# Output matrices end at tile 156, the context is turned inside the last two panels, and the loop takes all gate panels

## The diff under test

The output matrices are spread over tiles 36 to 156. The constants of the context's unit (`fu`) are made after tile 164, the sums of squares after tile 175, and one of the eight turns follows each of tiles 180 to 187. Panel 12 is no longer run ahead of the loop: the loop has all four gate panels, with two or three tiles in six of every seven steps. The corner block's write and the context's load are issued ahead of the last panels' results. The first two input matrices, which had places of their own and were built in panel 12, take the loop's places and are built behind tile 192. `turn` and `square` are the same as before.

```diff
-TILES_FIRST, TILES_B, TILE_M2A = 24, 36, 166
-U_TILES = 8
-G_TILES = {1 + 9 * p + s: (16 * (N_PRE + 1 + p) + 2 * s, 16 * (N_PRE + 1 + p) + 2 * s + 2) for p in range(3) for s in range(8)}
-GATE_OUT = {9 + 9 * p: N_PRE + 1 + p for p in range(3)}
+TILES_FIRST, TILES_B, TILES_CL, TILE_M2A = 24, 36, 156, 152
+FU_AFTER, SS_AFTER, U_AFTER = 164, 175, 180
+G_SPLIT = (0, 3, 6, 9, 12, 14, 16)
+G_TILES = {7 * p + s: (16 * (N_PRE + p) + G_SPLIT[s], 16 * (N_PRE + p) + G_SPLIT[s + 1]) for p in range(4) for s in range(6)}
+GATE_OUT = {7 * p + 6: N_PRE + p for p in range(4)}
...
-    return TILES_B + -(-(16 * N_PRE - TILES_B) * part // 96)
+    return TILES_B + -(-(TILES_CL - TILES_B) * part // 96)
...
 # GpSimd, behind the rows of ctx
+            while 16 * sent + 20 < KK_AFTER[15]:
+                proj_out(2 * sent)
+                proj_out(2 * sent + 1)
+                sent += 1
+            g.wait_ge(*emptied("kk", 15))
+            g.dma_start(kk_d, reg(R1, 3840)).then_inc(S["kk"], 16)
             for pn in range(sent, N_PRE):
                 proj_out(2 * pn)
                 proj_out(2 * pn + 1)
-            g.wait_ge(*emptied("kk", 15))
-            g.dma_start(kk_d, reg(R1, 3840)).then_inc(S["kk"], 16)
...
 # ScalarE, in the loop over the tiles of panels 0 to 11
+                if i == SS_AFTER - 2:
+                    a.wait_ge(S["ctx"], 16 * 4)
+                    for q in range(1, 8, 2):
+                        square(q)
+                if i == SS_AFTER + 3:
+                    rsqrt(rsu, varu, tmpu, 0)
+                if i == U_AFTER:
+                    for s in range(2):
+                        a.wait_ge(S[f"cl{s}"], 16 * 16)
+                    turn(0)
...
 # VectorE
-            bl(0)
-            tiles(16 * N_PRE + NG)
+            tiles(FU_AFTER + 2)
...
-            bl(1)
+            tiles(SS_AFTER - 3)
             v.wait_ge(S["ctx"], 16 * 4)
...
             for pc in range(8):
-                tiles(16 * N_PRE + U_TILES + min(pc + 3, 8))
+                tiles(min(U_AFTER + pc + 2, 16 * N_PRE))
                 u_piece(0, pc)
-            project(2 * N_PRE)
-            project(2 * N_PRE + 1)
-
+            tiles(16 * N_PRE)
+            bl(0)
+            tiles(G_TILES[0][1])
+            bl(1)
...
 # TensorE, in the loop over the tiles of panels 0 to 11
+                    done = 16 * pn + k + 1
+                    if done == FU_AFTER:
+                        unit_factors()
+                    if done == SS_AFTER:
+                        u_sums(0)
+                    if 0 <= done - U_AFTER < 8:
+                        u_turn(0, done - U_AFTER)
...
-            for i in range(U_TILES):
-                pre_tile(16 * N_PRE + i)
-                if i == NG - 1:
-                    u_sums(0)
-            for pc in range(8):
-                pre_tile(16 * N_PRE + U_TILES + pc)
-                u_turn(0, pc)
```

More of the change, by code:

```diff
@@ L208, in tables @@
                 bank.use(("kk", ch), GC)
+        if i + 1 == FU_AFTER:
+            bank.use(("fu",), GC)
+        if i + 1 == SS_AFTER:
+            bank.use(("ss", 0), GC)
+        if 0 <= i + 1 - U_AFTER < 8:
+            bank.use(("u", 0, i + 1 - U_AFTER), GC)
         if k == 15 and pn in MOD_AT_PRE:
             mod(MOD_AT_PRE[pn])
-    bank.use(("fu",), GC)
-    for i in range(U_TILES):
-        tile(16 * N_PRE + i)
-    bank.use(("ss", 0), GC)
-    for pc in range(8):
-        tile(16 * N_PRE + U_TILES + pc)
-        bank.use(("u", 0, pc), GC)
     for b in range(32):
@@ L489, in build @@
         bt = reg(R3 + 2048, 512)
-        bls_first, bt_first = [(reg(17536 + 1024 * i, 512), reg(18048 + 1024 * i, 512)) for i in range(2)], reg(19584, 512)
         def bl_at(b):
-            return (*bls_first[b], bt_first) if b < 2 else (*bls[b % 2], bt)
+            return *bls[b % 2], bt
         stA, stB = SF[:, 0:256], SF[:, 256:512]
@@ L725, in sync_program @@
                     mod(MOD_AT_PRE[pn])
-            load_w(("proj", N_PRE), win, 0, 512 * N_PRE)
             for b in range(32):
@@ L923, in gpsimd_program @@
             for b in range(32):
[L924 to L927, removed]
+                if b in GATE_OUT:
+                    proj_out(2 * GATE_OUT[b])
+                    proj_out(2 * GATE_OUT[b] + 1)
                 g.wait_ge(*emptied("bl", b, 1))
@@ L1163, in tile @@
                     a.wait_ge(S["clm"], 16)
-                elif i >= 16 * N_PRE + NG:
+                if i >= 16 * N_PRE + NG:
                     a.wait_ge(*tile_done(i - NG))
@@ L1193, in project, with square, turn @@
                     copy(buf, b[:, :], *empty(*key))
+            def square(q):
+                if q > 1:
+                    own()
+                act(MSB[:, 0:512], HC[:, q, :], ACT.Square, *o.up("sq" if q == 7 else "act"), accum_out=ssu[:, q:q + 1])
+            def turn(run):
+                a.wait_ge(S["rstd"], run + 1)
+                for q in range(1, 8, 2):
+                    src, dst = row_of(run, q)
+                    for e in range(2):
+                        act(dst[:, e], src[:, e], ACT.Copy, *o.up("turn_a" if e else "act"), scale=rsu[:, q:q + 1])
             for i in range(16 * N_PRE + NT):
@@ L1206, in scalar_program @@
                         mod(MOD_AT_PRE[pn])
-            def square(q):
-                if q > 1:
-                    own()
-                act(MSB[:, 0:512], HC[:, q, :], ACT.Square, *o.up("sq" if q == 7 else "act"), accum_out=ssu[:, q:q + 1])
-            def turn(run):
-                a.wait_ge(S["rstd"], run + 1)
-                for q in range(1, 8, 2):
-                    src, dst = row_of(run, q)
-                    for e in range(2):
-                        act(dst[:, e], src[:, e], ACT.Copy, *o.up("turn_a" if e else "act"), scale=rsu[:, q:q + 1])
[L1222 to L1237, removed]
-            project(2 * N_PRE)
-            a.wait_ge(*filled("u", 0, 7))
-            project(2 * N_PRE + 1)
+                if i == FU_AFTER:
+                    a.wait_ge(S["lamx"], 1)
+                    act(ls[:, 2:4], ls[:, 0:2], ACT.Exp, *o.up("lame"))
+                if i == SS_AFTER - 2:
+                    a.wait_ge(S["ctx"], 16 * 4)
+                    for q in range(1, 8, 2):
+                        square(q)
[5 more added lines that the diff above has]
+                    turn(0)
+            for i in range(*G_TILES[0]):
+                tile(i)
             def v_out(key, dst, d0):
@@ L1890, in vector_program @@
                     corners(ch - 1)
+            tiles(KK_AFTER[15])
             v.wait_ge(S["lam"], 64)
@@ L1896, in vector_program @@
             v.reduce_sum(ls[:, 1:2], lamv[:, 256:384], AX).then_inc(*o.up("lamx"))
[L1897 to L1900, removed]
+            tiles(KK_AFTER[15] + 1)
             corners(15)
@@ L1930, in bl @@
             def bl(b):
-                if b > 3:
+                if b > 1:
                     v.wait_ge(*filled("bl", b - 2, 1))
-                elif b < 2:
-                    v.wait_ge(*tile_done(16 * N_PRE - 1))
                 at = slice(4 * b, 4 * b + 4)
@@ L1952, in vector_program @@
                      *(empty("fu") if i == 3 else o.up("dve")))
-            bl(1)
+            v.wait_ge(S["lame"], 1)
+            tt(nlam, ls[:, 3:4], ls[:, 2:3], SUB)
+            own()
+            ts(nlam, nlam, -LAM_INIT, None, ADD, None)
+            tiles(SS_AFTER - 3)
             v.wait_ge(S["ctx"], 16 * 4)
@@ L1956, in vector_program @@
                 v.bn_stats(ssq6[:, q, :], HC[:, 2 * q, :]).then_inc(*o.up("dve"))
-            tiles(16 * N_PRE + NG + 1)
+            tiles(SS_AFTER - 1)
             own()
@@ L1967, in vector_program @@
             ts(even, even, 512.0, None, MUL, None, *o.up("sq_even"))
-            tiles(16 * N_PRE + NG + 2)
+            tiles(SS_AFTER + 1)
             u_norm(0)
-            tiles(16 * N_PRE + NG + 3)
+            tiles(SS_AFTER + 4)
             for s in range(2):
@@ L1973, in vector_program @@
             turn(0)
-            tiles(16 * N_PRE + U_TILES + 1)
+            tiles(U_AFTER + 1)
             v.wait_ge(S["kk"], 16)
             for pc in range(8):
-                tiles(16 * N_PRE + U_TILES + min(pc + 3, 8))
+                tiles(min(U_AFTER + pc + 2, 16 * N_PRE))
                 u_piece(0, pc)
-            project(2 * N_PRE)
-            project(2 * N_PRE + 1)
+            tiles(16 * N_PRE)
+            bl(0)
+            tiles(G_TILES[0][1])
+            bl(1)
             tiles(G_TILES[1][1])
@@ L2543, in corners @@
                 t.then_inc(*fill("kk", ch))
[L2545 to L2557, removed]
             def u_turn(run, pc):
@@ L2583, in u_sums, with unit_factors @@
                     t.then_inc(*fill("ss", 1))
[L2585 to L2591, removed]
-                pre_tile(16 * N_PRE + i)
-                if i == NG - 1:
-                    u_sums(0)
-            for pc in range(8):
-                pre_tile(16 * N_PRE + U_TILES + pc)
-                u_turn(0, pc)
```

(22 more changed lines are left out.)

## What the kernel has to compute

```python
# first block
proj = h @ w_in                       # 256 x 2048 by 2048 x 8192
q, k, v, g = jnp.split(proj, 4, axis=-1)
...
o = o.reshape(B, S, A_WIDTH) * jax.nn.silu(g)
...
# second block
h_ctx = modulate(rmsnorm(x_ctx, norm_mix_pre[layer]), csh1, csc1)
...
for direction in range(2):
    lam_bar, b_bar = s5_discretise(...)
    st_ctx = s5_scan(uc_ctx, lam_bar, b_bar, s0, reverse)
    s_ctx_final = st_ctx[:, 0] if reverse else st_ctx[:, -1]
    st_lat = s5_scan(uc_lat, lam_bar, b_bar, s_ctx_final, reverse)
    y_lat = y_lat + jnp.einsum('btgp,ghp->btgh', st_lat, c_mat).real
```

## Where the time went without the edit

| what | value |
|---|---|
| time, median of 3 runs (lowest to highest) | 2633.77 us (2629.77 to 2634.45) |
| the profiled execution: span | 2631.6 us |
| TensorE busy | 2410.6 us (92%) |
| VectorE busy | 1789.8 us (68%) |
| ScalarE busy | 1050.7 us (40%) |
| moved by DMA | 699.75 MB, mean 266 GB/s |
| chain that ended last | PE 74%, DVE 13%, DMA 9%, ACT 3% |

### One profiled run, no edit

How to read it: one execution, slowest core, us unless ns; L and a number is a source line. 1 busy time by engine, 2 the same in 40 slices (tenths; PEclk the granted TensorE clock), 3 DMA queues, 4 the chain that set the end, 5 groups by cost and what they waited for, 6 DMA issues and landing times.

```text
span 2631.6 us, 42442 instructions
## 1 busy us (share of the span) xinstructions
PE 2410.6 (92%) x17791; PEld 2017.8 (77%) x17791; DVE 1789.8 (68%) x2871; ACT 1050.7 (40%) x1588; POOL 176.1 (7%) x290
## 2 busy tenths in 40 slices
PE   5699999899789899989999686899799999999998
PEld 1488887677656698779887485688698998998986
DVE  4647779688766766877897648577654677554555
ACT  0243334354552323343663222444444443443443
POOL 1101333111100000211000000000000000000000
PEclk7799999899889999989999857999899999999999
DMA  9969998699678769979768887688455678655553
GB/s 352 337 230 348 367 342 284 197 355 347 254 280 292 267 246 342 385 274 321 254 228 324 261 319 294 239 272 276 147 185 192 216 272 282 222 179 191 191 164 109
DMA packets 317518, 699.75 MB, mean 266 GB/s; under 512 B 13648, under 2 KB 14160, under 8 KB 312464
## 3 DMA queue, kind: packets, MB, share of 16 engines
q1 hardware_dynamic: 298496, 627.29, 69.2%
q0 software_dynamic: 18560, 67.66, 7.1%
q10 hardware_dynamic: 272, 2.10, 0.2%
HBM read 646.78 MB, written 56.49 MB: 267 GB/s over the span
## 4 chain that ended last, share of the span: by engine, by line
PE 74%; DVE 13%; DMA 9%; ACT 3%; issue 1%; SPq 0%; POOL 0%; DVEq 0%; ACTq 0%
PE bank L2279 71%; DVE arena L1424 3%; DMA ring<-in_w_mod 3%; DVE sm L1424 2%; DVE ring_lo L1424 2%; PE bank L2282 1%; DVE LT L1432 1%; DMA ring<-in_a_w_in 1%; DMA ring<-in_kv_w 1%; DVE arena L1432 1%; DMA ring<-in_b_w_out 1%; PE bank L2567 1%; DMA arena<-in_ctx 1%; DMA ring<-in_b_w_in 1%; DMA arena<-arena 1%
## 5 line engine op out<-in xcount | busy, mean ns | idle before, releaser
L1424 DVE TENSOR_TENSOR ring_lo<-ring,w_hi 128x1024 fp32r<-128x1024 f32 (+1 forms) x380 | 427.5, 1133 | 342.4 <-ACT w_hi L1017 332.2
L1017 ACT CAST w_hi<-ring 128x1024 fp32r<-128x1024 f32 x316 | 330.2, 1048 | 470.4 <-PE bank L2279 468.4
L1017 ACT CAST att_w_hi<-ring 128x1024 fp32r<-128x1024 f32 x192 | 197.3, 1048 | 327.7 <-DMA ring<-in_kv_w 118.4
L1424 DVE TENSOR_TENSOR ring_lo<-ring,att_w_hi 128x1024 fp32r<-128x1024 f32 x192 | 233.7, 1221 | 127.3 <-ACT att_w_hi L1017 126.0
L2279 PE MATMUL bank<-in_hi,w_hi 128*128 128x256 f32 x1024 | 288.8, 282 | 1.1 <-ACT n L964 1.1
L2279 PE MATMUL bank<-in_lo,w_hi 128*128 128x256 f32 x1024 | 288.9, 282 | 0.0
L2279 PE MATMUL bank<-in_hi,ring_lo 128*128 128x256 f32 x1024 | 288.5, 282 | 0.0
L2279 PE MATMUL bank<-w_hi,hid_lo 128*128 128x512 f32 x640 | 256.7, 401 | 3.3 <-DVE ring_lo L1424 3.3
L2279 PE MATMUL bank<-att_w_hi,att_hi 128*128 128x512 f32 x512 | 210.3, 411 | 14.2 <-DVE ring_lo L1424 14.2
L2279 PE MATMUL bank<-ring_lo,att_hi 128*128 128x512 f32 x512 | 204.5, 399 | 0.0
L2279 PE MATMUL bank<-att_w_hi,att_lo 128*128 128x512 f32 x512 | 203.9, 398 | 0.0
(11 more groups left out here) (278 smaller groups left out, 5096.5 us busy)
## 6 DMA issues: line engine op xcount, KB each, us to landing
ring<-in_w_mod SPq DMA_DIRECT2D x192, 1024.0 KB, 9.5
ring<-in_a_w_in SPq DMA_DIRECT2D x64, 1024.0 KB, 8.1
ring<-in_w_mlp_in SPq DMA_DIRECT2D x64, 1024.0 KB, 5.3
ring<-in_w_mlp_out SPq DMA_DIRECT2D x64, 1024.0 KB, 5.1
ring<-in_kv_w_mod SPq DMA_DIRECT2D x32, 1024.0 KB, 10.6
ring<-in_kv_w SPq DMA_DIRECT2D x32, 1024.0 KB, 8.0
ring<-in_b_w_in SPq DMA_DIRECT2D x32, 1024.0 KB, 5.6
ring<-in_s_w_glu SPq DMA_DIRECT2D x32, 1024.0 KB, 5.3
```

Source lines behind the costliest of these rows:

```text
L1017: a.copy(whi(h), raw_half(h)).then_inc(*o.up("whi"))
L1424: return v.tensor_tensor(dst, x, y, op).then_inc(*(to or o.up("dve")))
```

## A guess before measuring

TensorE was taken to set the time around the change. The terms -51 + 10 + 22 + 8 + 2 = -9 us gave about 2625 us, with a range of 2608 to 2638.

## Measured

The kernel needs nearly the same time, 0.47% more.

The changed kernel takes 2647.83 us (median of 7 runs, 2639.84 to 2649.56) beside 2633.92 us before: the ratio is 1.0047, with a 95% interval of 1.0036 to 1.0058. The profiled executions span 2643.2 us and 2631.6 us. Nearly all of the 11.6 us between them arise ahead of the first weight load behind the recurrence loop, which is issued at 721.60 us and was at 710.16, 11.4 us earlier.

The account below looks back on a forecast made before the run.

Parts of the forecast that it names:

- 22 us for sixteen more tiles: In the recurrence loop: sixteen tiles of the first gate panel come back at 1.4 us each, and the loop cannot hide them.
- 51 us of serial work ahead of the loop: Between panel twelve's last corner products and the loop's first transposes: 51.2 us, mostly a serial chain, would go.
- about 10 us for turns and small products: Ahead of the loop: eight context turns at 1.10 us each come back, with the small products about 10 us in all.
- 8 us lost to the denser matrices: Ahead of the loop: VectorE leads from tile 128, 4 us; before that, matrix writes crowd weight loads, some 4 us more.
- 2 to the norm: Ahead of the loop: the norm's round trips between the engines cost perhaps 2 us.
- A dense matrix: Sixteen matrices over 120 tiles, 7.5 tiles each: 12.6 us on VectorE against 11.6 on TensorE.
- The way to a slower kernel that the prediction named: From tile 36, denser matrices hold VectorE and the weight queue, 4 us per panel: 30 us lost, 2645 us; slower: chance 0.20.

## Afterwards

### Why the prediction was wrong

The main cause of the slowdown is the recurrence loop: it takes 44.9 us longer to the end of its last gate panel, where the prediction counted 22 us for sixteen more tiles. The other 22.6 us are more than the 12.3 us that the 34.6 us gained ahead of the loop leave once the tiles are paid for. Of them 17.8 us are waits of TensorE (20.4 us of waiting in that stretch, 2.6 before). The larger part, 12.1 us, is for the input matrix that VectorE builds only behind the gate of a finished panel; 5.7 us are for weights and their low parts. The remaining 4.8 us agree with slower matmuls at the lower clock behind the three longest waits, which cost some 1.5, 1.6 and 1.7 us by an estimate from the starts of the matmuls in the trace; no run tests that part by itself.

Shown by runs: with VectorE building the next input matrix ahead of the gate alone, and the weights and their order untouched, the loop got 7.5 us shorter and the kernel gained 0.42%. So the order of work at the panel ends is shown as a cause. With the loop's modulation products moved to the panel ends alone, the loop got 7.7 us shorter and the kernel gained 0.32%, but most of the waiting that went was for weights, whose order moves with the products. With both the loop got 15.5 us shorter and the kernel gained 0.63%, which puts it 0.16% under the kernel before (interval 0.02 to 0.29%).

Point by point:

- That 51 us of serial work ahead of the loop go, and about 10 us for turns and small products come back, was right in sum: the prediction had the loop start 31 us earlier, with 8 us lost to the denser matrices and 2 to the norm, and it starts 34.6 us earlier. The terms were not measured one by one. A dense matrix was forecast at 12.6 us of VectorE, and the last ones took 12.3 and 12.9. The 8 us of loss hardly show: from 195 us to the loop TensorE waited 4.4 us, where it was 15.6 us before. With panel 12 put back ahead of the loop, the rest of the change made the kernel 0.26% faster (0.07 to 0.45%).
- That sixteen tiles in the loop cost 22 us, and nothing else, is the step that failed: the loop grew by 44.9 us, and the prediction had no term for waits at the panel ends. One tile does cost 1.4 us, but the loop was taken for a sum of TensorE's work, since TensorE was busy in 68.66 of 70 us there. It was that busy because products stood in its gaps at two panel ends. The Trainium skill says in "Perfetto Trace Analysis", section "Identifying the Most-Contended Engine", that matmul busy time is a poor measure of how near TensorE is to its best, because pipelined instructions look smaller in a trace. That reason was not tested here; what the traces show is another one, that the 98% hid two gaps that a schedule had filled.
- What was overlooked can be read in the diff: the panel ends move from steps 9, 18 and 27 to 6, 13, 20 and 27, and the modulation products' steps do not. VectorE, which works in order, stops at each end for the gate of a panel that TensorE has not finished, and builds the matrix for TensorE's next step only behind it. Before, a product of 4.7 us covered that at two of three ends, and 1.20 and 1.21 us of waiting stayed. Now TensorE stood 7.25 us at step 6 and 6.11 at step 20, where no product stands, and 0.20 us at step 13, where one does. VectorE was also further ahead when it stopped: it waited 22.5 us for the sigmoids in the loop, not 8.3. The third tile in most steps may be the reason; no run shows that.
- Behind those two waits the transposes took 1.97 us instead of 1.09, and the granted clock was 0.50 from 543 to 549 us and from 645 to 651 us, which is the level of 1.2 GHz; before it was 1.00 in the loop. The Trainium skill's "TensorE: Matmul & The Clock Gate", section "Why this matters for your kernels", says that idle gaps between bursts bring the clock down; the trace agrees, after gaps of 7.25 and 6.11 us, and after one of 3.93 us too, where the next matmul still took 0.47 us but those from 600.5 us on took 0.63 instead of 0.39.
- The way to a slower kernel that the prediction named, matrices that hold up the weights from tile 36 on, did not come: those 4.4 us of waiting ahead of the loop are ten short waits for low parts of tiles. That its figure, 2645 us, lies near the measured time is chance.
- Weights had a part, about a third: the 5.7 us of waiting, and some 1.6 us of slower matmuls behind the longest of these waits. That one is the first tile behind the second panel's end, 3.93 us late; its load was issued at 578.62 us, after a wait for ring slots, and landed 19.52 us later. The tile was as late (3.86 us) when only VectorE's order was changed, and in time when the products were moved, alone or with VectorE's order.

### What to carry to other kernels

When a change moves the ends of a stage inside a pipelined loop, look at what else is pinned to step numbers: work that fills a wait does so only as long as it stands where the wait is. Before adding tiles to a loop that looks full, follow one stage end through every in-order engine, who stops there and what stands behind that on its queue, and price that wait as well as the tiles. An engine that runs ahead and then waits for a late result should first do the work that others need of it.

### What the runs showed of the hardware beyond that

In the changed kernel TensorE's clock fell behind waits of 7.25, 6.11 and 3.93 us; behind those of 1.20 and 1.21 us in the loop before the change it stayed at 1.00. With the modulation products moved to the panel ends, matmuls slowed to 0.63 us behind a wait of 2.69 us as well, so filling most of a gap did not keep the clock up. Moving the products and changing VectorE's order, each alone, shortened the loop by 7.7 and 7.5 us, and both together by 15.5, so in the traces the two add up; by the ratios (0.32%, 0.42% and 0.63%) they do so within the intervals. One execution of a kernel differs from the next by more than most of these steps: the kernel before ran between 2625.47 and 2644.48 us in 31 runs beside the experiments, so differences of 10 us are read from the ratios and their intervals.
